# A transformer block with mixture of experts on one core: modulation rows spread by DMA, the second norm's root and shift moved behind the router's product

**Profile.** One profiled execution on the slowest core, in us unless ns is written; L12 is line 12 of the kernel. 1 busy time (PEld: TensorE's weight loads), 2 busy tenths in 40 slices (PEclk: granted clock), 3 DMA queues, 4 the chain that ended last, 5 costly groups with the idle time before them and its releaser, 6 DMA issues.

```text
span 1983.4 us, 26579 instructions
## 1 busy us (share of the span) xinstructions
PE 1863.6 (94%) x9971; PEld 1093.8 (55%) x9971; DVE 689.6 (35%) x1341; ACT 420.5 (21%) x598; POOL 246.5 (12%) x125
## 2 busy tenths in 40 slices
PE   4599989999899999998699999999999999999995
PEld 0187678888899999797433333333333333333331
DVE  0011586686434434334542222222222222222223
ACT  1001111111332332433111211211112112112111
POOL 1000000000555555474000000000000000000000
PEclk7789999999899999999599999999999999999997
DMA  9934568784766766795489999999999999999991
GB/s 398 406 107 149 190 212 290 225 279 153 247 203 217 257 203 213 242 291 195 202 362 424 425 414 417 422 415 417 420 414 419 419 415 418 417 415 423 415 397 43
DMA packets 230585, 624.31 MB, mean 315 GB/s; under 512 B 10240, under 2 KB 186392, under 8 KB 187032
## 3 DMA queue, kind: packets, MB, share of 16 engines
q1 hardware_dynamic: 228784, 619.34, 81.8%
q10 hardware_dynamic: 1772, 4.59, 0.6%
HBM read 621.80 MB, written 2.10 MB: 315 GB/s over the span
## 4 chain that ended last, share of the span: by engine, by line
PE 86%; DMA 6%; DVE 5%; ACT 1%; issue 1%; DVEq 0%; SPq 0%; ACTq 0%
PE bank_A L1113 22%; PE bank_T L1099 11%; PE bank_A L760 11%; PE bank_L L1065 6%; PE bank_L L950 6%; DMA weight_slots<-in_w_ada 5%; PE bank_OM L1088 4%; PE bank_A L966 3%; PE bank_A L967 3%; PE bank_A L965 3%; PE bank_T L1088 3%; DVE ada_acc L1212 2%; PE bank_L L1074 2%; PE bank_A L1127 1%; PE bank_A L1019 1%
## 5 line engine op out<-in xcount | busy, mean ns | idle before, releaser
L1113 PE MATMUL bank_A<-weight_slots,region_m 128*64 128x512 f32 x2048 | 452.0, 594 | 1.2 <-ACT region_m L708 1.2
L1113 PEld LDWEIGHTS bank_A<-weight_slots,region_m 128*64 128x64 f32 x2048 | 144.2, 137 | 299.1 <-issue 299.1
L760 PE MATMUL bank_A<-region_a,weight_slots 128*128 128x256 f32 x1344 | 300.6, 385 | 2.3 <-DVE region_a L1240 2.3
L760 PEld LDWEIGHTS bank_A<-region_a,weight_slots 128*128 128x128 f32 x1344 | 258.0, 193 | 40.9 <-issue 5.7
L1099 PE MATMUL bank_T<-weight_slots,region_m 128*64 128x512 f32 x1024 | 232.3, 595 | 1.5 <-DVE region_m L1635 1.5
L1619 DVE TENSOR_TENSOR x_resid<-x_resid,bank_OM 128x512 f32<-128x512 f32 x130 | 83.5, 684 | 398.5 <-PE bank_OM L1088 398.5
L1212 DVE SCALAR_TENSOR_TENSOR ada_acc<-weight_slots,c_T,ada_acc 128x256 f32<-128x256 f32 x360 | 188.7, 524 | 12.9
L446 POOL TENSOR_TENSOR weights_low<-weight_slots,weights_high 128x1024 fp32r<-128x1024 f32 x64 | 157.7, 2474 | 200.7 <-ACT weights_high L592 198.9
L1639 DVE TENSOR_TENSOR region_m<-bank_T,probs_T 128x1024 f32<-128x1024 f32 x32 | 39.2, 1224 | 333.0 <-PE bank_T L1099 333.0
L965 PE MATMUL bank_A<-h_high,weights_high 128*128 128x256 f32 x512 | 147.8, 289 | 0.0
L966 PE MATMUL bank_A<-h_low,weights_high 128*128 128x256 f32 x512 | 144.8, 283 | 0.0
(11 more groups left out here) (290 smaller groups left out, 1831.6 us busy)
## 6 DMA issues: line engine op xcount, KB each, us to landing
weight_slots<-in_w_e_gate SPq DMA_DIRECT2D x128, 1024.0 KB, 9.4
weight_slots<-in_w_e_up SPq DMA_DIRECT2D x128, 1024.0 KB, 11.5
weight_slots<-in_w_e_down SPq DMA_DIRECT2D x64, 2048.0 KB, 9.1
weight_slots<-in_w_ada SPq DMA_DIRECT2D x48, 2048.0 KB, 9.5
weight_slots<-in_w_in SPq DMA_DIRECT2D x38, 2048.0 KB, 13.5
weight_slots<-in_w_o SPq DMA_DIRECT2D x8, 2048.0 KB, 11.1
weight_slots<-in_w_a_up SPq DMA_DIRECT2D x16, 512.0 KB, 4.1
weight_slots<-in_w_b_out SPq DMA_DIRECT2D x8, 1024.0 KB, 8.1
```

The source lines that it names most:

```text
L760: last = mm(bank[name][:, 0:S], w[:, k, j * P:(j + 1) * P], hT[:, k, :], start=(k == 0), stop=(k == KC - 1))
L1113: last = mm(A0[g * TILE:(g + 1) * TILE, :], hsel[:, ks % HC, ks // HC, :], w[:, g, k, :], start=(ks == 0), stop=(ks == KC - 1), skip_group ...
```

**Starting point.**

| what | value |
|---|---|
| time, median of 3 runs | 1980.43 us (1979.83 to 1983.59) |
| the profiled execution: its own time, span | 1985.24 us, 1983.4 us |
| TensorE (PE) busy | 1863.6 us, 94% |
| VectorE (DVE), ScalarE (ACT), GpSimd (POOL) busy | 689.6, 420.5, 246.5 us |
| mean DMA rate over the span | 315 GB/s |
| chain that ended last | PE 86%, DMA 6%, DVE 5% |
| VectorE's multiply 128x1024 out of bank_T, x32 | 1,224 ns each |

**Reference program.**

```python
mod = (silu(c) @ w_ada + b_ada)
sh1, sc1, g1, sh2, sc2, g2 = jnp.split(mod, 6, axis=-1)
...
x = x + g1 * (merged @ w_o)
h = _rmsnorm(x, g_norm_ffn) * (1.0 + sc2) + sh2
g_logits = h @ w_rg + b_rg          # 4 groups
e_logits = h @ w_re + b_re          # 32 experts
...                                 # softmax over groups, top 2 experts in the chosen group
y[n] = sum_e combine[n, e] * ((silu(h[n] @ w_gate[e]) * (h[n] @ w_up[e])) @ w_down[e])
x = x + g2 * y
out = _rmsnorm(x, g_norm_final)
```

**Change tried.**

- SyncE spreads g1 and sc2 over the partitions with eight DMAs inside the chip, and later g2 with four; the modulation rows are kept on 32 partitions each for this. TensorE's spreading products and ScalarE's copies of them go.
- The shift sh2 is laid out by DMA as columns (b2c). Sixteen small products give its share of the logits.
- VectorE multiplies each unit of the residual by the gain in the output stage (xa), in the order that the transposes want. The root no longer enters there: it is applied at the logits and in the gather mask. The shift is added when the turned tokens are evicted, which moves from ScalarE to VectorE.
- The transposes read xa. Their evictions alternate between ScalarE and VectorE.
- In the router's product its weights are the stationary side; its result is turned back by three small products with a sum matrix (pairs).
- Loads of the first expert's gate and up weights no longer wait for the end of the output stage.

```diff
-        A2B, B2B = RB[:, 0:2048], RB[:, 2048:4096]
-        h2 = RH[:, :].rearrange("p (h k q) -> p h k q", h=HALVES, k=KC)
+        A2B = RB[:, 0:2048]
+        b2c = modT[:, 0, :]
+        xa = (RH[:, 2048:4096], RB[:, 2048:4096])
+        lgT = RA[:, 1280:1280 + S + 1]
+        pairs = RA[:, 1600:1600 + GROUPS + EXPERTS]
...
+            filled(sp, "A1", "gate", 7, 1)
+            emptied(sp, "M", "out")
+            for v, dst in ((0, g1B), (2, A2B)):
+                for j in range(4):
+                    sp.dma_start(dst[32 * j:32 * j + 32, :], modrow[32 * v:32 * v + 32, :]).then_inc(spread_in, 16)
+            for j in range(4):
+                sp.dma_start(b2c[32 * j:32 * j + 32, :],
+                             modrow[32 + j:33 + j, 512 * j:512 * j + 512].rearrange("o (p k) -> o p k", k=KC))\
+                    .then_inc(b2_in, 16)
...
+            for n in range(4):
+                load_in(n, 0, 0)
+
+            sp.wait_ge(full["T1"], before("T1", "shift"))
+            emptied(sp, "M", "norm2")
+            for g in range(2):
+                for j in range(2):
+                    rows = slice(64 * g + 32 * j, 64 * g + 32 * j + 32)
+                    sp.dma_start(g2s[rows, :], modrow[96:128, g * 1024:(g + 1) * 1024]).then_inc(g2_in, 16)
+            for n in range(2):
+                load_down(n, 0, 0)
+            load_expert(1, 1)
...
+            pool.wait_ge(full["T1"], before("T1", "shift"))
+            g.memset(lgT, 0.0).then_inc(pairs_ready, 1)
+            g.tensor_tensor(pairs, ident[:, 0:GROUPS + EXPERTS], ident[:, 64:64 + GROUPS + EXPERTS], ALU.add)\
+                .then_inc(pairs_ready, 1)
...
-            for turn, dst in enumerate((g1B, B2B, A2B)):
-                for q, name in enumerate(("L0", "L1", "T0", "T1")):
-                    filled(act, name, "spread", 0, turn)
-                    a.activation(dst[:, q * 512:(q + 1) * 512], bank[name], ACT.Copy).then_inc(free[name], 1)
...
-            for q, name in enumerate(("L0", "L1", "T0", "T1")):
-                filled(act, name, "spread2")
-                r = slice(64 * (q // 2), 64 * (q // 2) + 64)
-                a.activation(g2s[r, (q % 2) * 512:(q % 2 + 1) * 512], bank[name][r, :], ACT.Copy)\
-                    .then_inc(free[name], 1)
-            for n, name in enumerate(("L0", "L1", "T0", "T1", "A0", "A1", "O", "M")):
-                h, k = n // 4, (n % 4) * 4
-                filled(act, name, "norm2")
-                a.activation(h2T[:, k:k + 4, h * P:(h + 1) * P],
-                             bank[name].rearrange("p (k t) -> p k t", k=4), ACT.Copy).then_inc(free[name], 1)
-
-            act.wait_ge(h2_ready, 4)
+            filled(act, "L0", "shift")
+            act.wait_ge(pairs_ready, 2)
+            for g in range(2):
+                r = slice(64 * g, 64 * g + GROUPS + EXPERTS)
+                a.activation(lgT[r, S:S + 1], bank["L0"][r, 0:1], ACT.Copy).then_inc(lgT_ready, 1)
+            act.wait_ge(lgT_ready, 2)
+            act.sem_inc(free["L0"], 1)
+            for n, name in enumerate(NORM2):
+                if n == 2:
+                    act.wait_ge(ms_ready, 2)
+                    a.activation(st[:, 4:6], st[:, 2:4], ACT.Sqrt).then_inc(root_ready, 1)
+                if n % 2 == 0:
+                    turned_back(act, a.copy, n, name)
+            filled(act, "L0", "route")
+            r = slice(0, GROUPS + EXPERTS)
+            a.activation(lgT[r, 0:S], bank["L0"][r, 0:S], ACT.Copy).then_inc(lgT_ready, 1)
...
-            def turned_evac(t):
-
-                act.wait_ge(turned_done, t + 1)
-                a.activation(RM[:, 0:1024], pairL[:, :], ACT.Copy).then_inc(hsel_ready, 1)
...
-            def spread_rows(v, phase, turn):
-
-                for q, name in enumerate(("L0", "L1", "T0", "T1")):
-                    emptied(pe, name, phase, 0, turn)
-                    mm(bank[name], ident[:, 32 * v:32 * v + 1].to_broadcast([P, P]),
-                       modrow[:, q * 512:(q + 1) * 512], start=True, stop=True).then_inc(full[name], 1)
-
-
             emptied(pe, "M", "out")
-            for turn, v in enumerate((0, 1, 2)):
...
-            emptied(pe, "M", "norm2")
-            spread_rows(3, "spread2", 0)
-
-            transposes(h2, "norm2", h2_ready)
-
-            emptied(pe, "A0", "route")
-            for name in ("L0", "L1", "T0", "T1"):
-                emptied(pe, name, "route")
-            for name in ("A1", "O", "M"):
-                emptied(pe, name, "route")
+            emptied(pe, "L0", "shift")
+            pe.wait_ge(b2_in, 16 * 4)
             pe.wait_ge(wr_ready, 2)
+            for k in range(KC):
+                g = k % 2
+                last = mm(bank["L0"][64 * g:64 * g + GROUPS + EXPERTS, 0:1], wr[:, k, :], b2c[:, k:k + 1],
+                          start=(k < 2), stop=(k >= KC - 2), skip_group_check=True)
+            last.then_inc(full["L0"], 1)
+            for n, name in enumerate(NORM2):
+                h, k = n // 4, (n % 4) * 4
+                pe.wait_ge(xa_ready, 15 + h)
+                emptied(pe, name, "norm2")
+                for q in range(4):
+                    last = nc.tensor.transpose(bank[name][:, q * P:(q + 1) * P],
+                                               xa[h][:, (k + q) * P:(k + q + 1) * P], ident[:, :])
+                last.then_inc(full[name], 1)
+
             for h in range(HALVES):
+                for name in NORM2[4 * h:4 * h + 4]:
+                    emptied(pe, name, "route")
                 for k in range(KC):
-                    last = mm(A0[:, 64 * h:64 * h + GROUPS + EXPERTS], h2T[:, k, h * P:(h + 1) * P], wr[:, k, :],
-                              start=(k == 0), stop=(k == KC - 1))
+                    g = k % 2
+                    last = mm(bank["L0"][64 * g:64 * g + GROUPS + EXPERTS, h * P:(h + 1) * P], wr[:, k, :],
+                              h2T[:, k, h * P:(h + 1) * P], start=(k < 2), stop=(k >= KC - 2),
+                              skip_group_check=True)
+            last.then_inc(full["L0"], 1)
+
+            pe.wait_ge(lgT_ready, 4)
+            for n in range(3):
+                t = lgT[:, n * P:(n + 1) * P] if n < 2 else lgT[:, S:S + 1].to_broadcast([P, P])
+                last = mm(A0[:, 64 * n:64 * n + GROUPS + EXPERTS], t, pairs, start=True, stop=True)
             last.then_inc(full["A0"], 1)
...
-                            at = h * D + g * 1024 + q * 512
+                            at = g * 1024 + q * 512
                             last = mm(pairL[g * TILE:(g + 1) * TILE, q * 512:(q + 1) * 512], pg[:, h, :],
-                                      RH[:, at:at + 512], start=(h == 0), stop=(h == HALVES - 1),
+                                      xa[h][:, at:at + 512], start=(h == 0), stop=(h == HALVES - 1),
                                       skip_group_check=True)
...
-            for name in ("L0", "L1", "T0", "T1"):
-                emptied(dve, name, "spread", 0, 1)
+            dve.wait_ge(fgain_in, 16)
+            dve.wait_ge(spread_in, 16 * 8)
+            v.scalar_tensor_tensor(out=A2B, in0=A2B, scalar=1.0, in1=fgain, op0=ALU.add, op1=ALU.mult)\
+                .then_inc(gain2_ready, 1)
+            dve.wait_ge(gain2_ready, 1)
+
             def out_run(i):
                 for b in range(2):
                     at = i * 512 + b * UNIT
@@ -1422,46 +1454,43 @@
                         o = xr[:, h, bass.ds(at, UNIT)]
                         v.tensor_tensor(o, o, yb[:, h, :], ALU.add).then_inc(x2_ready, 1)
                         dve.wait_ge(x2_ready, i * 4 + 2 * b + h + 1)
+                        v.tensor_tensor(xa[h].rearrange("p (k q) -> p k q", k=KC)[:, :, bass.ds(i * 32 + b * 16, 16)],
+                                        o.rearrange("p (q k) -> p k q", k=KC),
+                                        A2B[:, bass.ds(at, UNIT)].rearrange("p (q k) -> p k q", k=KC),
+                                        ALU.mult).then_inc(xa_ready, 1)
...
+            dve.wait_ge(xa_ready, 16)
             dve.wait_ge(ssq_ready, 2 + 16)
             link(v.tensor_reduce(st[:, 0:2], sq[:, :, :], AX, ALU.add))
-            inverse_root(0, ms_ready, root_ready, 2)
-            for name in ("L0", "L1"):
-                emptied(dve, name, "spread2")
-            for h in range(HALVES):
-                for c in range(2):
-
-                    ks = slice(c * HC, (c + 1) * HC)
-                    gain2, shift2, x2 = (t.rearrange("p (q k) -> p k q", k=KC)[:, ks, :]
-                                         for t in (A2B, B2B, xr[:, h, :]))
-                    link(v.scalar_tensor_tensor(out=h2[:, h, ks, :], in0=x2, scalar=st[:, 6 + h:7 + h], in1=gain2,
-                                                op0=ALU.mult, op1=ALU.mult))
-                    v.tensor_tensor(h2[:, h, ks, :], h2[:, h, ks, :], shift2, ALU.add).then_inc(h2_ready, 1)
+
+            def two_back():
+                for n in (1, 3):
+                    turned_back(dve, v.tensor_copy, n, NORM2[n])
+
```

(158 more changed lines are left out.)

**Outcome.** New time over old: 1.0483, so slower.

The changed kernel takes 2077.44 us (2076.67 to 2078.83, 4 runs) against 1982.01 us before (1979.83 to 1986.38, 4 runs): ratio 1.0483, 95% interval 1.0469 to 1.0498. It is 95 us slower. The forecast was 1954 us.

What follows compares the result with a forecast made beforehand. TensorE was taken to bound the kernel: always busy in the expert loop, waiting for a serial chain ahead of it. Savings of 6 + 20 = 26 us gave 1954 us; the strongest case against, a late eviction, gave 1991 us.

Steps and rivals of the forecast that it cites:

- under the second down product, no cost expected: Expert loop: the turned tokens' eviction, about 1.2 us, moves from ScalarE to VectorE and hides under a 3.6 us product.
- The way to the other side: Expert loop: VectorE is late with the eviction, 1.2 us shows in each of 31 tiles, +37 us, so 1991; no chance given.
- the two transitions: Gate to output and output to experts, ahead of the loop: savings of 6 and 20 us move the loop forward whole.
- Gate to output: Before the output stage: without spreading rows TensorE starts 7.9 us earlier, less 2 us for the clock, net 6 us.
- The 2 us set aside for the clock: Start of the output stage: after idling 7 us, TensorE does part of its next work at the low clock, 2 us back.
- Output to the logits: Last residual to the logits at VectorE, ahead of the experts: 35.5 us becomes 15.5, net 20 us, 14 to 24.
- a clock that holds: Output to experts: the saving is up to 24 us if the clock holds, 14 if it does not; no chance given.
- the shift's sixteen products: Output to experts: the shift products with their copy take about 2 us.
- the eight banks: Output to experts: eight banks of transposes take 4.4 us at the full clock.
- the last eviction: Output to experts: the last eviction, behind the transposes, takes 0.8 us.
- The router: Output to experts: the router with stationary weights takes about 3.5 us instead of 13.84.
- The two more passes of VectorE in each unit of the output stage: Output stage: two more 128x256 passes fit in a 14 us unit; an addition of that size took 1.8 us.

**Why the prediction was wrong.**

**The main cause.** The change made the kernel 95 us slower (2077.44 against 1982.01 us) because VectorE evicts the turned tokens of the next tile at the very end of each tile, behind the wait for the second down product and behind a multiply of 1.22 us. TensorE needs these tokens for its next product, so it stands idle 2.54 us a tile, 80.0 us in all. In three tiles of four its clock is also lower behind the idleness, which costs another 1.5 to 1.7 us. The loop over the experts lost 122.85 us by this, and the stretch ahead of it had gained 30.66 us. With one variable renamed, so that the eviction comes ahead of the wait, the same kernel took 1955.59 us, 0.986 of before; with only the late eviction added to the kernel before, it took 2106.86 us.

**The step that failed: "under the second down product, no cost expected".** The forecast let VectorE evict the next tile's turned tokens, 1.2 us, while TensorE does the second down product, 3.6 us. That needs the eviction to be issued ahead of VectorE's wait for this product, as the branch `if not last:` in the diff has it. But a loop further up in the same function, unchanged and so not shown as changed, assigns to the name `last`. The branch was never taken, and the eviction was issued after the multiply: the tokens were turned at 1496.53, VectorE was idle until 1500.38, and still the eviction came only behind the multiply, at 1501.53. The Trainium skill, "TensorE: Matmul & The Clock Gate", section "Architectural detail: the array is 16× 32×32, not 1× 128×128", calls the queues of ScalarE and VectorE strict FIFO. The trace agrees: in the 3.9 us from 1496.53 to 1500.38 the idle VectorE did not take the eviction ahead of the multiply. Where it did stand ahead of the wait, the step was right: it ended 2.5 us before the down product, and tiles took 30.15 us as before.

**The way to the other side was named and priced too low.** The forecast gave 1991 us to a late eviction, as 1.2 us in each of 31 tiles. The loop lost 122.85 us, or 3.96 us a tile: 2.54 us of idleness (1.14 us from the start of the multiply to that of the eviction, 1.22 us for the eviction, the rest issue time), 0.22 us in the first products, and 37.4 us in all for the clock. Neither the multiply ahead of the eviction nor the clock was in the price.

**The clock.** TensorE ran at the full level (2.4 GHz) through the loop before, at 1.00 granted. Behind the 2.5 us wait it was granted 0.60 on average over the next 3.1 us, between the full and the half level (1.2 GHz), and the products took 8.78 instead of 7.09 us. With the wait filled by products whose results nobody uses, the kernel took 2042.69 us, 34.8 us less: its tiles all lasted 32.95 us, as long as a tile of the changed kernel with the wait and no slowing. With the eviction between the wait for the second down product and the multiply, TensorE idled 1.4 us a tile, its products took 7.09 us every time, and the kernel took 2003.76 us. The Trainium skill, "TensorE: Matmul & The Clock Gate", section "HAM oscillation — how this bites in real kernels", describes this shape: a loop that waits once in each pass comes back throttled and pays the transition again and again. The loop there waits 3 to 5 us and is throttled in every pass. The trace agrees in the shape: here a wait of 2.54 us did it, in three tiles of four, for 37.4 us in all.

**The gain at the two transitions was real, and the close total is partly luck.** Forecast were 6 us between gate and output and 20 us between output and experts, and 1954 us for a loop left alone; the kernel with the rename took 1955.59 us, with a loop as long as before (973.45 against 973.46 us). But the traces give more than 26 us: counted from the start of VectorE's last run of the gate (805.10 before, 804.64 in the changed kernel, 806.28 with the rename), the first tile starts 30.2 us earlier in the changed kernel and 30.1 us with the rename. The medians with the rename and before differ by 25.4 us (24 to 32 us by the interval of the ratio). What makes up the difference is not shown; that last run of the gate alone starts between 803.53 and 806.28 in the six executions profiled.
- Gate to output: the output stage starts at 811.88 instead of 819.96, 8.1 us earlier (0.45 us of it is an earlier gate end, so 7.6 us against 7.9 forecast). The idle stretch ahead of it is 9.15 us, and the first group of products then takes 3.64 instead of 1.93 us; the granted clock is 0.66 from 811.88 to 819.90. By the last residual 5.15 us are left (927.05 against 932.20), or 4.7 us without the earlier gate. The 2 us set aside for the clock were nearer 3.
- Output to the logits: 35.9 us before, 10.2 us after, so 25.7 us against a forecast of 20. For a clock that holds 24 was given, though the forecast's own terms come to 22. It held: over this stretch the granted clock is 1.00 after. Before it was 0.62; TensorE was busy 24.55 of 35.90 us, 13.84 us of that in the router at a granted clock of 0.50, and waited for VectorE's norm passes ahead of it. Terms that were too high: the shift's sixteen products took 0.73 us and ran mostly under VectorE's last additions (2 us with their copy in the forecast; 1.23 us of waiting for ScalarE's copies is what shows), the eight banks took 3.7 us (4.4), the last eviction does not show (0.8), and nothing was lost to the clock (2). The router took 3.64 us (3.5). Part of that gain is the clock and not the new form: at full clock the old form would take about half of 13.84, 6.9 us, by an estimate from the two clocks alone, which no run tested.

The windows of the two kernels over this stretch, before and then after (busy us of TensorE, its weight loads, VectorE, ScalarE, GpSimd; granted clock, DMA share, GB/s):

```profile
932.20:968.10 35.90, 24.55 (x104) 20.73 (x104) 17.38 (x18) 10.20 (x17) 0.08 (x1) 0.62 0.92 380
```

```profile
927.50:937.30 9.80, 8.16 (x102) 7.65 (x102) 5.32 (x15) 5.72 (x12) 0.09 (x1) 1.00 1.02 317
```

- Behind the logits nothing was gained: they come 30.8 us earlier, and the first tile starts 30.66 us earlier. The gather behind the routing decision ran at a low clock in both kernels, 6.57 us before at 0.55 and 6.34 us after at 0.58, where the same products take 3.58 us in the loop.
- The two more passes of VectorE in each unit of the output stage fitted, as forecast: it still waits 7.2 us of a 14.0 us unit for TensorE.

**What was left open.** The DMAs that spread the rows were not tried apart from the other parts. In the kernel with the rename TensorE waits for none of them in the trace; whether they slow other transfers was not looked at.

**What to carry to other kernels.**

When a buffer's eviction changes its engine, find its place in the issue order that the trace or the built program shows, not in the source's branches; in a helper with a flag, look for a second use of the flag's name in the whole function, also in lines that the diff leaves alone. VectorE took its instructions in the order of issue here, even when the input of a later one was ready and the engine idle; so an eviction that the critical path needs belongs ahead of any wait that ends later than its input. A saving of 25 us once is lost to a wait of a microsecond in a loop of 32 passes, and such a wait can cost twice, once while TensorE is idle and once behind it, at a lower clock.

**What the runs showed of the hardware.**

- A wait of 2.54 us once in 30 us of otherwise dense products lowered the granted clock behind it in three passes of four, in a regular pattern (32.91, 34.60, 34.60, 34.4 us) in two different kernels; a wait of about 1.4 us, in the same place, never did (31.78 us in each pass).
- The penalty was not paid in the wait but behind it: 0.60 granted over 3.1 us, 0.92 over the next 5.7 us, then 1.00; 1.5 to 1.7 us a time.
- Eight banks of transposes and the 32 router products with the weights stationary took 3.7 and 3.64 us at the full clock; with the tokens stationary and at the half clock (0.50 granted) the router products alone took 13.84 us. The two differ in form and in clock, and no run parts them.
- VectorE's scaled copy with a stride of 16 elements, 128x256, took 0.61 to 0.65 us. The plain addition ahead of it on the same engine took 0.42 us in the last unit, when GpSimd was idle, and 1.66 to 2.08 us in the seven units in which GpSimd split weights. That GpSimd is the cause was not tested; the scaled copies began while GpSimd was between two operations.
